# Modulation biases carried as a ninth piece of the weight stream, three waits reordered, in a two-block transformer kernel

## Chip, cores and metric

One Trainium2 chip, one core. The metric is the time of one execution on the device in microseconds (us), the median of three runs. Engine names follow the profile: PE is the matrix engine and PEld its weight load, DVE the vector engine, ACT the scalar engine, POOL and SP the two others, which here mostly start DMAs.

## The reference, cut to what matters

A sequence of 1024 tokens with 1024 channels goes through two blocks. The first has gated linear attention and a mixture of 64 experts. The second is modulated by a condition vector and holds the parts that are changed here:

```python
mod = (silu(c) @ w_ada + b_ada)              # 6 sections of 1024
sh_m, sc_m, g_m, sh_f, sc_f, g_f = split(mod, 6)
h = rmsnorm(x) * (1 + sc_m) + sh_m
z, xbc, dt_raw, q, k, v = split(h @ w_in)
y_ssd = ssd_mixer(...)                        # chunks of 64 tokens, 8 heads
y_att = chunk_attention(q, k, v, rel_bias)
x = x + g_m * (concat(y_ssd, y_att) @ w_out)
h = rmsnorm(x) * (1 + sc_f) + sh_f
x = x + g_f * conv_ffn(h, w_up, w_down)
```

In the state-space mixer each chunk of 64 tokens has masked decays inside the chunk (`y_diag`), a state of 128 x 64 per head that is carried from chunk to chunk, and the state's share of the output (`y_off`). Its result is multiplied by silu(z) and normalised.

## The kernel before, in words

The program is a row of stages. Each stage gives every engine its own list of instructions, the lists wait for each other through semaphores, and a stage ends when all engines have ended theirs. So a stage costs what its longest chain costs, and work of a later stage can't start in an earlier one, except for DMAs that were issued there.

**Modulation** (L507 to L536, L539 to L568). The product of the 1024 condition values with a section of 1024 columns of `w_ada` is spread over the long matrix stages. POOL fetches the section in eight pieces of 128x1024 (512 KB) into two buffers in turn (L524); it issues piece n once piece n-2 has been used. DVE multiplies each piece by a column of condition values and adds it to a 128x1024 sum (L532, L535). What is left is the sum over the 128 partitions, which PE makes later with a matmul against ones: `sum_to_columns` (L539) gives a section as 8 columns, one matmul of one column for each, `sum_to_rows` (L547) gives it as a row on all partitions, two matmuls of 512 columns. The bias row is added by a second matmul with one row (L543, L552) for every first one, and the bias comes by two DMAs of 4 KB that SP issues at the start of the stage (`load_bias_rows`, L565); PE waits for them before its first such matmul. Two sections at a time are summed in each of three stages:

- `back_and_logits` (L1009): the last projection of the first mixer and the router logits. After the loop over 8 token tiles DVE scales the last tile's transposed channels (`channels_out(7)`, L1151), PE then makes the last tile's logits (L1088), DVE copies them out. `router` (L1185) follows: a long chain of small DVE steps, PE makes ranks, counts and a table, and the columns of shift and scale (L542, L543), which DVE takes last (L559 to L562). SP meanwhile issues the weights of the first four experts, 12 MB, behind the bias rows. `experts` then gathers tokens by POOL and reloads weights as they become free.
- `mixer_projections` (L1705): DVE adds four pieces behind each of the last four weight splits (L1997), while PE has long runs of matmuls.
- `project_back` (L945): DVE adds one piece after each of its 16 output tiles (L1000). The columns for it are made at the start of `ffn_norm` (L2506), a stage that also takes the squares, scales four token tiles (L2546), and turns them by 32 transposes (L2576); PE waits until DVE has read the columns before it transposes.

**State space** (`state_space`, L2006). The loop runs over 8 tiles of 128 tokens, two chunks each. PE's order for tile p is: `update` (L2107, what the tile adds to the state), `off` of the first chunk (L2116), `turn(p + 1)` (L2090 to L2097: transposes of the next tile to token order and its products B by C), `diag` (L2126), `off` of the second chunk, `seg(p + 2)` (L2082, the sums of steps under the decays, for the tile after the next). DVE's order is: state times decay (L2187), state in the middle (L2190), the next tile's `by_tokens` (L2158 to L2160, which waits for `turn`), state times decay and state at the end (L2194, L2197), `to_end` (L2164, which `update(p + 1)` waits for), `within` (L2169), `weighted_steps(p + 2)` (L2152, which `seg(p + 2)` waits for), and the output in four steps (L2204, L2207, L2209, L2214). ACT takes exponentials of `seg` and copies B.

**The normalisation after attention** (`mixer_norm`, L2374). ACT and DVE sum squares, ACT takes roots, DVE inverts. PE makes both gate sections as rows (L551, L552), DVE copies each to SBUF (L2410), then scales the 8 tiles (L2412), and PE waits for all 8 before the first of 32 transposes (L2426), which ACT and DVE take out, split in a high and a low part (L174, L183).

The order inside a tile, on PE (L2137 to L2145):

```python
update(p)
off(p, 0, S, state_ready, off0_ready)
if p + 1 < TT:
    turn(p + 1)
diag(p)
off(p, 1, S_mid, mid_ready, off_ready)
if p + 2 < TT:
    seg(p + 2)
```

## Time and profile before

| what | value |
|---|---|
| median of the three runs | 2814.64 us (2814.05 to 2816.74) |
| the profiled execution's own time | 2813.97 us |
| its span, first to last instruction | 2812.2 us |
| busy: PE, PEld, DVE, ACT, POOL | 84%, 59%, 42%, 27%, 4% |
| mean granted clock of PE, as a share of 2.4 GHz | 0.913 |

The profile is of one execution. Its own time is the span and 1.8 us around it. Busy shares are means over stages with quite different limits, so they say where an engine is heavily used and not what ends a stage; for that one reads the timeline and the waits of the stage in question. A timeline row gives start, length, engine, line and operation of an instruction or of several like it in a row; in brackets stands how long the engine had been idle and who released it. `q` behind an engine's name is its sequencer, "issue" is waiting for nothing that the profile shows.

### The profile page before, as it was taken

The numbers are of one execution on the slowest core, as the hardware profiler recorded it, in microseconds if no ns is written. First come the engines' busy times: TensorE is split into PE (matmuls) and PEld (weight loads), VectorE is DVE, ScalarE is ACT, GpSimd is POOL, SyncE is SP. The second block draws the span as 40 slices with busy tenths as digits, with TensorE's granted clock in tenths as the row PEclk, the third lists the DMA queues.
The fourth block names the chain that finished last, engine by engine and source line by source line (L and its number), as shares of the span: only waits on it lengthen the run. The fifth ranks groups of instructions, "written<-read, shape, count | busy, mean of one in ns | idle before, by whom it ended". The sixth has DMA issues, their size and how long they took to land. (4 is left out here: it accounts for less than half of the span.)

```text
span 2812.2 us, 30604 instructions
## 1 busy us (share of the span) xinstructions
PE 2350.4 (84%) x11081; PEld 1650.3 (59%) x11081; DVE 1171.6 (42%) x2161; ACT 752.2 (27%) x1214; POOL 116.6 (4%) x163
## 2 busy tenths in 40 slices
PE   5999866696878778839999778889899896899897
PEld 4688633585323223316888446567688685688685
DVE  3320155554111111135343565445666623677613
ACT  3221223410000000037221125521444311344411
POOL 0000000002111111100000000000000000000000
PEclk9899978796999999969999889988999998899998
DMA  4011201345999999934123200035232323132322
GB/s 157 17 59 52 97 1 46 142 150 215 411 418 415 412 412 403 405 141 161 40 79 130 95 20 20 1 127 172 68 94 92 105 97 135 60 97 90 104 98 83
DMA packets 157346, 416.27 MB, mean 148 GB/s; under 512 B 21319, under 2 KB 66606, under 8 KB 140876
## 3 DMA queue, kind: packets, MB, share of 16 engines
q1 hardware_dynamic: 139980, 371.07, 35.4%
q0 software_dynamic: 17280, 44.07, 4.5%
q8 instruction: 52, 0.85, 0.1%
q14 instruction: 34, 0.28, 0.0%
HBM read 389.61 MB, written 45.38 MB: 155 GB/s over the span
## 5 line engine op out<-in xcount | busy, mean ns | idle before, releaser
L2619 PE MATMUL ps_up<-big_rounded,weight_ring_rounded 128*128 128x512 f32 x2112 | 496.5, 397 | 18.3 <-DVE weight_ring_rounded L2501 18.3
L2619 PEld LDWEIGHTS ps_up<-big_rounded,weight_ring_rounded 128*128 128x128 f32 x2112 | 400.2, 190 | 114.3 <-DVE weight_ring_rounded L2501 9.8
L1411 PE MATMUL ps_hid<-big,gatheredT 128*64 128x512 f32 x1024 | 260.1, 666 | 80.0 <-DMA big<-in_moe_w_dram 78.7
L2742 PE MATMUL ps_down<-weight_ring_rounded,hidden_rounded 128*128 128x512 f32 x1056 | 249.8, 399 | 24.1 <-DVE weight_ring_rounded L2501 24.1
L2501 DVE TENSOR_TENSOR weight_ring_rounded<-weight_ring,weight_ring_rounded 128x1024 fp32r<-128x1024 f32 x132 | 160.5, 1223 | 237.9 <-ACT weight_ring_rounded L2495 236.5
L2742 PEld LDWEIGHTS ps_down<-weight_ring_rounded,hidden_rounded 128*128 128x128 f32 x1056 | 201.0, 191 | 72.9 <-DVE weight_ring_rounded L2501 25.0
L1411 PEld LDWEIGHTS ps_hid<-big,gatheredT 128*64 128x64 f32 x1024 | 89.7, 153 | 249.3 <-issue 247.5
L2495 ACT ACTIVATE weight_ring_rounded<-weight_ring 128x1024 fp32r<-128x1024 f32 x132 | 138.3, 1057 | 236.9 <-DMA weight_ring<-in_w_down_dram 173.7
L360 PE MATMUL ps_mix_in<-big_rounded,weight_ring_rounded 128*128 128x512 f32 x768 | 180.3, 397 | 0.0
L360 PE MATMUL ps_gla_in<-weight_ring_rounded,big_rounded 128*128 128x512 f32 x768 | 178.6, 395 | 0.0
L315 DVE TENSOR_TENSOR weight_ring_rounded<-weight_ring,weight_ring_rounded 128x2048 fp32r<-128x2048 f32 x30 | 68.4, 2290 | 250.7 <-ACT weight_ring_rounded L310 250.5
L360 PEld LDWEIGHTS ps_mix_in<-big_rounded,weight_ring_rounded 128*128 128x128 f32 x768 | 145.8, 190 | 34.1
L360 PEld LDWEIGHTS ps_gla_in<-weight_ring_rounded,big_rounded 128*128 128x128 f32 x768 | 144.7, 188 | 33.8
L1453 DVE TENSOR_TENSOR hidden<-ps_hid,silu 128x256 f32<-128x256 f32 x32 | 13.6, 425 | 334.0 <-ACT silu L1443 334.0
L1428 PE MATMUL ps_y<-big,hiddenT 128*64 128x512 f32 x512 | 116.9, 598 | 17.9 <-ACT hiddenT L1448 17.9
L2688 DVE SCALAR_TENSOR_TENSOR up_conv<-up_raw,conv_cols,up_conv 128x512 f32<-128x512 f32 x176 | 124.5, 749 | 14.3 <-issue 13.7
L360 PE MATMUL ps_back<-weight_ring_rounded,big_rounded 128*128 128x512 f32 x384 | 92.0, 403 | 7.4 <-DVE weight_ring_rounded L315 7.4
L1443 ACT ACTIVATE silu<-ps_hid 128x256 f32<-128x256 f32 x32 | 12.3, 385 | 310.8 <-PE ps_hid L1411 310.8
L360 PE MATMUL ps_gla_in<-big_rounded,weight_ring_rounded 128*128 128x512 f32 x384 | 92.3, 403 | 2.8 <-DVE big_rounded L183 2.0
L360 PEld LDWEIGHTS ps_back<-weight_ring_rounded,big_rounded 128*128 128x128 f32 x384 | 74.2, 193 | 25.1 <-issue 7.7
L360 PEld LDWEIGHTS ps_gla_in<-big_rounded,weight_ring_rounded 128*128 128x128 f32 x384 | 73.8, 193 | 22.2 <-DVE log_gates L660 2.4
L2645 ACT COPY up_raw<-ps_up 128x512 f32<-128x512 f32 x88 | 51.8, 589 | 115.3 <-PE ps_up L2619 115.3
(415 smaller groups left out, 2840.2 us busy)
## 6 DMA issues: line engine op xcount, KB each, us to landing
big<-in_moe_w_dram SPq DMA_DIRECT2D x192, 1024.0 KB, 20.3
weight_ring<-in_w_up_dram SPq DMA_DIRECT2D x176, 256.0 KB, 2.9
weight_ring<-in_w_down_dram SPq DMA_DIRECT2D x88, 256.0 KB, 2.8
ada_piece<-in_w_ada_dram POOLq DMA_DIRECT2D x32, 512.0 KB, 4.1
weight_ring<-in_gla_w_in_dram SPq DMA_DIRECT2D x12, 1024.0 KB, 4.9
weight_ring<-in_w_in_dram SPq DMA_DIRECT2D x12, 1024.0 KB, 6.0
big<-in_x_dram SPq DMA_DIRECT2D x16, 512.0 KB, 9.1
contribution_now<-contributions SPq DMA_DIRECT2D x16, 512.0 KB, 4.8
```

What stands on the lines that cost most here:

```text
L315: dve.tensor_tensor(R(self.low[i % 2]), self.low[i % 2], rounded(self.high[i % 2]), ALU.subtract).then_inc(self.split, 1)
L360: last = pe.matmul(ps[:, n, :], view(left), view(right), start=first, stop=final)
L1411: last = pe.matmul(B.psU[rows_of_half(h), s, :].rearrange("p (w n) -> p w n", w=2), B.xT[s][:, k, rows_of_half(h)], m.w13[u][:, :, k, :], ...
L1428: last = pe.matmul(B.psY[rows_of_half(h), c, :], B.hidT[s][:, f, rows_of_half(h)], m.w2[u][:, f, c * HALF:(c + 1) * HALF], start=(f == 0), ...
L1443: return act.activation(B.sil[s][0:n, :], B.psU[0:n, s, 0:FF], ACT.Silu)
L1453: return dve.tensor_tensor(B.hid[s][0:n, :], B.psU[0:n, s, FF:2 * FF], B.sil[s][0:n, :], ALU.mult)
L2495: act.activation(R(self.high[s]), self.low[s], ACT.Copy).then_inc(self.high_made, 1)
L2501: dve.tensor_tensor(R(self.low[s]), self.low[s], rounded(self.high[s]), ALU.subtract).then_inc(self.split, 1)
L2619: last = pe.matmul(ps[:, 4 * s + n, :], R(weights[i][:, k, c * P:(c + 1) * P]), R(m.hT[j](2 * q + k)), start=(q == k == i == j == 0), stop ...
L2645: act.copy(raw[c][x][:, PAD:PAD + HALF], ps[:, 4 * s + 2 * c + x, :]).then_inc(ps_free, 1)
L2688: ins = dve.scalar_tensor_tensor(conv[c][x][:, :], raw[c][x][:, j:j + HALF], m.conv_cols[:, col(b * 2 + (j * 2 * FT + x * FT + c))], conv[ ...
L2742: last = pe.matmul(ps[:, t, c, :], u[i][:, k, t * P:(t + 1) * P], R(weights[j][:, c, :]), start=(k == i == j == 0), stop=(k == FT - 1 and ...
```

## The change

Four things are altered.

1. Each section of the modulation is now nine pieces: eight of the weights and the bias row as the ninth, which POOL loads into partition 0 of a piece buffer and DVE adds to row 0 of the sum. `load_bias_rows`, its six DMAs on SP, its buffers and the wait of PE for them are gone, and so is every second matmul of `sum_to_columns` and `sum_to_rows`. Two sections are 18 pieces: `back_and_logits` adds the last two ahead of `channels_out(7)`, `project_back` adds three at its last tile instead of one, `mixer_projections` adds five in a group instead of four.
2. In `state_space` PE makes `turn(p + 1)` before the first `off(p)`, and DVE makes `weighted_steps(p + 2)` right after the state in the middle, ahead of `by_tokens(p + 1)`.
3. In `mixer_norm` ACT copies the gates to SBUF instead of DVE, and PE waits for four scaled tiles before the first transposes and for eight before the second.
4. In `ffn_norm` PE waits for DVE's reading of the columns only before the last group of transposes, the one that writes the same bank.

```diff
@@ -506,50 +506,53 @@
...
+    STEPS = KT + 1
...
         self.used = nc.alloc_semaphore(fresh("ada_used"))
-        self.w, self.c_act, self.sections, self.sums = a["w_ada_2"][0], m.c_act, sections, sums
-        self.count = KT * len(sections)
+        self.w, self.b, self.c_act, self.sections, self.sums = a["w_ada_2"][0], a["b_ada_2"], m.c_act, sections, sums
+        self.count = self.STEPS * len(sections)
...
         for n in range(self.count):
-            k, at = n % KT, self.sections[n // KT] * D
+            k, at = n % self.STEPS, self.sections[n // self.STEPS] * D
             if n >= 2:
                 pool.wait_ge(self.used, n - 1)
-            pool.dma_start(self.piece[n % 2][:, :], self.w[k * P:(k + 1) * P, at:at + D]).then_inc(self.loaded[n % 2], 16)
+            if k < KT:
+                pool.dma_start(self.piece[n % 2][:, :], self.w[k * P:(k + 1) * P, at:at + D]).then_inc(self.loaded[n % 2], 16)
+            else:
+                pool.dma_start(self.piece[n % 2][0:1, :], self.b[0:1, at:at + D]).then_inc(self.loaded[n % 2], 16)
...
         for n in range(first, min(end, self.count)):
-            k, total = n % KT, self.sums[n // KT]
+            k, total, piece = n % self.STEPS, self.sums[n // self.STEPS], self.piece[n % 2]
             dve.wait_ge(self.loaded[n % 2], 16 * (n // 2 + 1))
             if k == 0:
-                dve.tensor_scalar(total, self.piece[n % 2][:, :], self.c_act[:, 0:1], None, ALU.mult).then_inc(self.used, 1)
+                dve.tensor_scalar(total, piece[:, :], self.c_act[:, 0:1], None, ALU.mult).then_inc(self.used, 1)
+                continue
+            dve.drain()
+            if k < KT:
+                dve.scalar_tensor_tensor(total, piece[:, :], self.c_act[:, k:k + 1], total, ALU.mult, ALU.add)\
+                    .then_inc(self.used, 1)
             else:
-                dve.drain()
-                dve.scalar_tensor_tensor(total, self.piece[n % 2][:, :], self.c_act[:, k:k + 1], total, ALU.mult, ALU.add)\
-                    .then_inc(self.used, 1)
-def sum_to_columns(pe, m, out, total, b_row):
+                dve.tensor_tensor(total[0:1, :], piece[0:1, :], total[0:1, :], ALU.add).then_inc(self.used, 1)
+def sum_to_columns(pe, m, out, total):
     for j in range(KT):
-        pe.matmul(out[:, j:j + 1], total[:, j * P:(j + 1) * P], m.ones[:, 0:1], start=True, stop=False)
-        last = pe.matmul(out[:, j:j + 1], b_row[0:1, j * P:(j + 1) * P], m.ones[0:1, 0:1], start=False, stop=True)
+        last = pe.matmul(out[:, j:j + 1], total[:, j * P:(j + 1) * P], m.ones[:, 0:1], start=True, stop=True)
     return last
-def sum_to_rows(pe, m, out, total, b_row):
+def sum_to_rows(pe, m, out, total):
     for h in range(2):
-        cols = slice(h * HALF, (h + 1) * HALF)
-        pe.matmul(out[:, h, :], m.ones[:, :], total[:, cols], start=True, stop=False)
-        last = pe.matmul(out[:, h, :], m.ones[0:1, :], b_row[0:1, cols], start=False, stop=True)
+        last = pe.matmul(out[:, h, :], m.ones[:, :], total[:, h * HALF:(h + 1) * HALF], start=True, stop=True)
     return last
@@ -560,12 +563,6 @@
...
-def load_bias_rows(sp, a, rows, sections, arrived):
-    for i, section in enumerate(sections):
-        sp.dma_start(rows[0:1, i * D:(i + 1) * D], a["b_ada_2"][0:1, section * D:(section + 1) * D]).then_inc(arrived, 16)
...
@@ -997,7 +994,7 @@
...
                 dve.tensor_tensor(resid[:, t, cols], x, resid[:, t, cols], ALU.add).then_inc(added, 1)
-                mod.add(dve, n, n + 1)
+                mod.add(dve, n, n + 1 if n + 1 < 2 * TT else mod.count)
                 if n == 4:
...
@@ -1166,6 +1163,7 @@
...
                     add(0, t + 3)
+            mod.add(dve, 2 * TT, mod.count)
             channels_out(TT - 1)
...
@@ -1214,14 +1212,12 @@
...
         summed_before, diffed = sem("summed_before"), sem("diffed")
-        ada_rows = sb("ada_bias_rows", [1, 2 * D])
         psm = ctx.enter_context(nc.psum_tensor("ps_mod", [P, 2 * KT], F32))
-        ada_arrived, ada_summed = sem("ada_bias"), sem("ada_summed")
+        ada_summed = sem("ada_summed")
         block = ctx.enter_context(nc.Block())
...
         def _(sp):
-            load_bias_rows(sp, a, ada_rows, (0, 1), ada_arrived)
             for h in range(2):
...
@@ -1234,9 +1230,8 @@
...
             pe.matmul(psc[:, :], m.ones[:, :], total[:, :], start=True, stop=True).then_inc(ranked, 1)
-            pe.wait_ge(ada_arrived, 32)
             for i, section in enumerate((m.gate_mix, m.gate_ffn)):
-                last = sum_to_columns(pe, m, psm[:, i * KT:(i + 1) * KT], section, ada_rows[0:1, i * D:(i + 1) * D])
+                last = sum_to_columns(pe, m, psm[:, i * KT:(i + 1) * KT], section)
                 if i == 0:
...
@@ -1994,7 +1989,7 @@
...
                 m.ring.make_low(dve, 2 * FIRST + i)
-                mod.add(dve, 4 * (i - 8), 4 * (i - 7))
+                mod.add(dve, 5 * (i - 8), 5 * (i - 7))
...
@@ -2136,9 +2131,9 @@
...
                 update(p)
-                off(p, 0, S, state_ready, off0_ready)
                 if p + 1 < TT:
                     turn(p + 1)
+                off(p, 0, S, state_ready, off0_ready)
                 diag(p)
...
@@ -2188,6 +2183,8 @@
...
                 dve.tensor_tensor(S_mid[:, :, :], by_head(psU[:, 0, :]), tmp[:, :, :], ALU.add).then_inc(mid_ready, 1)
+                if p + 2 < TT:
+                    weighted_steps(p + 2)
                 if p + 1 < TT:
...
@@ -2198,8 +2195,6 @@
...
                     within(p + 1)
-                if p + 2 < TT:
-                    weighted_steps(p + 2)
                 dve.wait_ge(off_ready, p + 1)
...
@@ -2380,14 +2375,10 @@
...
             sem(n) for n in ("y_summed", "y_meaned", "y_rooted", "y_normed", "catT_ready", "catT_free", "catT_high"))
-        ada_rows = sb("ada_gate_rows", [1, 2 * D])
         psg = ctx.enter_context(nc.psum_tensor("ps_gates", [P, 2, 2, HALF], F32))
-        ada_arrived, ada_summed = sem("ada_gate_bias"), sem("ada_gates_summed")
+        ada_summed = sem("ada_gates_summed")
         block = ctx.enter_context(nc.Block())
-        @block.sync
-        def _(sp):
-            load_bias_rows(sp, a, ada_rows, (2, 5), ada_arrived)
         y = m.z
...
@@ -2397,6 +2388,9 @@
...
             inverse_rms(act, None, ss[:, :], root[:, :], None, HALF, squares, roots)
+            for i, gate in enumerate((m.gate_mix, m.gate_ffn)):
+                act.wait_ge(ada_summed, i + 1)
+                act.activation(gate[:, :].rearrange("p (h n) -> p h n", h=2), psg[:, i], ACT.Copy)
             high_from_banks(act, m.cat[0], gain, ps, ps_ready, high_made, SH // 2)
...
@@ -2405,21 +2399,18 @@
...
             inverse_rms(None, dve, None, root[:, :], inv[:, :], HALF, squares, roots)
-            for i, gate in enumerate((m.gate_mix, m.gate_ffn)):
-                dve.wait_ge(ada_summed, i + 1)
-                dve.tensor_copy(gate[:, :].rearrange("p (h n) -> p h n", h=2), psg[:, i])
             for t in range(TT):
...
         def _(pe):
-            pe.wait_ge(ada_arrived, 32)
             for i, total in enumerate((m.gate_mix, m.gate_ffn)):
-                sum_to_rows(pe, m, psg[:, i], total, ada_rows[0:1, i * D:(i + 1) * D]).then_inc(ada_summed, 1)
-            pe.wait_ge(normed, TT)
+                sum_to_rows(pe, m, psg[:, i], total).then_inc(ada_summed, 1)
             for n in range(SH):
                 k, half = n // 2, n % 2
+                if n < 2:
+                    pe.wait_ge(normed, 4 * half + 4)
                 if n >= 4:
...
@@ -2512,14 +2503,12 @@
...
             sem("h_" + n) for n in ("sums", "meaned", "rooted", "scaled", "turned", "made", "high", "x3_stored"))
-        ada_rows = sb("ada_ffn_rows", [1, 2 * D]) if h == 0 else None
-        ada_arrived, ada_summed, ada_read = sem("h_ada_bias"), sem("h_ada_summed"), sem("h_ada_read")
+        ada_summed, ada_read = sem("h_ada_summed"), sem("h_ada_read")
         block = ctx.enter_context(nc.Block())
...
             if h == 0:
-                load_bias_rows(sp, a, ada_rows, (3, 4), ada_arrived)
                 sp.dma_start(m.x3_dram.rearrange("(t p) d -> p t d", p=P), m.b3).then_inc(stored, 16)
...
@@ -2565,13 +2554,13 @@
...
             if h == 0:
-                pe.wait_ge(ada_arrived, 32)
                 for i, total in enumerate(m.ffn_sums):
-                    last = sum_to_columns(pe, m, ps[:, KT - 1, i * KT:(i + 1) * KT], total, ada_rows[0:1, i * D:(i + 1) * D])
+                    last = sum_to_columns(pe, m, ps[:, KT - 1, i * KT:(i + 1) * KT], total)
                 last.then_inc(ada_summed, 1)
-                pe.wait_ge(ada_read, 1)
             pe.wait_ge(scaled, TH)
             for k in range(KT):
+                if h == 0 and k == KT - 1:
+                    pe.wait_ge(ada_read, 1)
                 for t in range(TH):
...
```

## Rows read from the trace of the kernel before

**Rows 1.** Stretches: PE, PEld, DVE, ACT, POOL busy us, PEclk, DMA share, GB/s.
```profile
680.00:682.00 2.00, 0.29 (x2) 0.21 (x1) 1.04 (x5) 0.00 (x0) 0.00 (x0) 0.50 0.96 379
700.00:1300.00 600.00, 450.14 (x1988) 184.21 (x1984) 126.91 (x243) 96.69 (x209) 69.68 (x70) 0.90 0.90 364
1561.50:1653.50 92.00, 67.35 (x536) 37.31 (x536) 71.61 (x125) 9.41 (x18) 0.00 (x0) 0.81 0.15 57
1653.50:1815.70 162.20, 130.52 (x1152) 100.72 (x1152) 79.69 (x304) 88.76 (x224) 0.00 (x0) 0.96 0.06 17
```

**Rows 2.** State space: waits (us in total, times, longest); instructions of the state's tile.
```profile
DVE x_dt L2158 <- PE ps_small L2097: 13.0, 8, 2.4
...
L2187 DVE TENSOR_TENSOR ssd_tmp<-ssd_state,decays x8: 685/693/694, 1568.3 to 1647.3; 128x512 f32<-128x512 f32 x8
```

**Rows 3.** Timeline, second token tile: start, us, engine, line, [idle before <-releaser].
```profile
1579.99 0.69 DVE L2187 TENSOR_TENSOR ssd_tmp<-ssd_state,decays 128x512 f32<-128x512 f32 x1
...
1581.56 0.66 PE L2090 MATMUL ps_tokens<-ident,big 128*128 128x128 f32 x4
...
1582.87 0.69 DVE L2158 TENSOR_TENSOR x_dt<-ps_tokens,dt 128x512 f32<-128x512 f32 x1 [1.41 <-PE ps_small L2097]
...
1583.83 1.08 PE L2116 MATMUL ps_off<-ssd_mid,big 128*64 128x256 f32 x4
...
1587.83 1.97 PE L2082 MATMUL ps_seg<-big,own_after 64*64 64x512 f32 x4 [2.92 <-DVE big L2152]
...
1590.78 0.69 DVE L2187 TENSOR_TENSOR ssd_tmp<-ssd_state,decays 128x512 f32<-128x512 f32 x1
1591.73 1.97 PE L2116 MATMUL ps_off<-ssd_state,big 128*64 128x256 f32 x4
```

**Rows 4.** Timeline, the normalisation after attention.
```profile
1817.64 1.12 PE L551 MATMUL ps_gates<-gate_mix,ones 128*128 128x512 f32 x2 [2.74 <-DMA ada_gate_rows<-in_b_ada_dram]
...
1820.65 0.20 DVE L216 RECIPROCAL y_inv<-y_root 128x8 f32<-128x8 f32 x1 [1.11 <-ACT y_root L213]
...
1824.41 2.08 PE L551 MATMUL ps_gates<-gate_ffn,ones 128*128 128x512 f32 x2
...
1833.67 3.25 DVE L2412 TENSOR_SCALAR big<-big,y_inv 128x512 f32<-128x512 f32 x8
1836.97 6.60 PE L2426 MATMUL ps_catT<-ident,big 128*128 128x128 f32 x32 [4.48 <-DVE big L2412]
```

**Rows 5.** Timeline, router logits, router, first expert pair.
```profile
640.93 6.94 PE L1088 MATMUL ps_back_tiles<-w_router,x_channels 128*128 128x72 f32 x32
...
641.18 1.29 DVE L1151 TENSOR_TENSOR x_channels<-ps_back_tiles,ffn_norm_cols 128x512 f32<-128x512 f32 x2 [0.69 <-PE ps_back_tiles L1080]
...
680.33 0.17 DVE L559 COPY shift_mix<-ps_mod 128x8 f32<-128x8 f32 x1 [4.53 <-PE ps_mod L543]
...
688.05 1.97 PE L1398 MATMUL ps_xT<-ident,gathered 128*128 128x128 f32 x8 [7.76 <-DMA gathered<-normed_tokens,gather_now]
```

**Rows 6.** Timeline, pieces of the modulation weights, two stages.
```profile
628.27 0.53 POOL L524 DMA_DIRECT2D ada_piece<-in_w_ada_dram  x1 [3.27 <-DVE gate_ffn L535]
...
635.34 1.28 DVE L535 SCALAR_TENSOR_TENSOR gate_ffn<-ada_piece,c_act,gate_ffn 128x1024 f32<-128x1024 f32 x1 [0.59 <-DMA ada_piece<-in_w_ada_dram]
...
1941.55 0.53 POOL L524 DMA_DIRECT2D ada_piece<-in_w_ada_dram  x1 [2.40 <-DVE ada_sum L535]
1942.71 1.28 DVE L535 SCALAR_TENSOR_TENSOR ada_sum<-ada_piece,c_act,ada_sum 128x1024 f32<-128x1024 f32 x1
...
1945.61 1.28 DVE L535 SCALAR_TENSOR_TENSOR ada_sum<-ada_piece,c_act,ada_sum 128x1024 f32<-128x1024 f32 x1 [0.24 <-DMA ada_piece<-in_w_ada_dram]
```

**Rows 7.** Timeline, the normalisation ahead of the feed-forward part.
```profile
1948.96 0.58 PE L542 MATMUL ps_h<-ones,ada_sum 128*128 128x1 f32 x2 [5.91 <-DMA ada_ffn_rows<-in_b_ada_dram]
...
1950.70 2.74 DVE L2546 TENSOR_SCALAR big<-big,h_inv 128x1024 f32<-128x1024 f32 x4
...
1966.03 5.25 PE L2576 MATMUL ps_h<-ident,big 128*128 128x128 f32 x32 [0.58 <-DVE scale_ffn L562]
```

## The prediction

> **What bounds the kernel now.** I read the stretches of the span first, to see which stages keep an engine or the DMA engines full. From 700 to 1300 us, the experts, the DMA share is 0.90 at 364 GB/s [rows 1]: that stage ends when its weights are in, so it only moves as a whole, by as much as its first pair starts earlier or later. The state-space stage keeps no engine full, PE 67 of 92 us and DVE 72 of 92 [rows 1], so waits set its end. Then I read who waited for whom in that stage, and then the timelines of the stages that the change touches, for the one question of which wait ends last. The state space is DVE's chain with one hole in each tile [rows 2, 3]. The two normalisations and the router are PE's chains of sums for the modulation, with DVE ready and waiting [rows 4, 5, 7]. None of these lies beside other work: the next stage can't start, so a microsecond off their chains is one off the total.
>
> **State space.** DVE's period for a tile is 1590.78 - 1579.99 = 10.79 us. In it DVE idles 1.41 us before the next tile's tokens, because PE makes `turn` only after the first `off` [rows 3]; over all tiles this wait is 13.0 us, 8 times, longest 2.4 [rows 2]. With `turn` first, and with the 0.6 us of `weighted_steps` put into the hole, tokens are asked for later and are ready sooner. What is late next? PE waited 2.92 us for `weighted_steps` before `seg`, and `update` of the next tile stands behind `seg` in PE's list [rows 3]. With the steps made some 5 us earlier, `seg` follows the second `off`, which ended at 1583.83 + 1.08 = 1584.91, and is done by about 1586.9 even at 1.97 us; `update` can then start with its operand, at about 1586.6 to 1586.9 in the same tile's time, and is done before 1589, two microseconds before DVE needs it at 1591.5. `turn` behind it takes 1.3 us (1581.56 to 1582.87) and is early as well, and `off` after it is needed only 4 us later. So DVE never waits: its period is 10.79 less 1.41, less 0.08 that a start from idle costs against two operations in a row, 9.30 us. Tile starts run from 1568.3 to 1647.3 today, 79.0 us for seven periods [rows 2]. New: five of 9.30; the first I put at 10.3, since its `update` comes late whatever the order; the seventh at 8.7, having no steps to make. That is 65.5, and 13.5 us less. Bounds: 12.4, the listed 13.0 less the 0.6 that lies ahead of the first tile, and 14.2, with nothing late in the first tile.
>
> **Normalisation after attention.** Today PE starts the gate sums at 1817.64, after a wait for the bias DMA, and ends them 4.48 us before 1836.97, at 1832.49: eight matmuls, mostly at 2.0 us each as the row at 1824.41 shows, the first at 1.1 [rows 4]. Four remain. The wait was worth about 1.7 us (the same wait in rows 7 is 1948.96 less the stage's start at 1947.2, 1.8 us), so the sums start at 1815.9 and end at 1823.9 at 2.0 us each, or at 1820.2 at 1.06. DVE had its inverses at 1820.85 [rows 4] and no longer copies gates; its 8 scalings of 3.25 us end at 1824.2, four of them at 1822.5. ACT's two copies, about 1.1 us each, are done before the first transpose is out. So transposes start at 1823.9 instead of 1836.97, and what follows moves with them: 13.1 us less. If the sums run at the full level, DVE's scalings end last, and DVE goes on at 1824.2 where it began to take out transposes 14.6 us later: bounds 12.7 and 14.6. I take 13.1, because PE ran at the slower pace for 12 us of back-to-back matmuls here.
>
> **Router and logits.** DVE is done with its own chain at 675.8 and then waits 4.53 us until 680.33 for PE's columns [rows 5]. Without eight matmuls per section, at 0.52 us each (rows 7 show 32 in the 16.5 us from 1948.96 to 1965.45), PE has the columns more than 8 us sooner, so the whole wait goes: 4.5 us less. The six bias DMAs leave SP's queue; the two here stood ahead of the experts' weights, which start a little sooner. Against that, two more pieces stand ahead of `channels_out(7)`. The seventeenth is issued when the fifteenth is used, at 635.34 + 1.28 + 0.2 = 636.8; a landing takes 1945.61 - 1941.55 = 4.1 us [rows 6], so it is added from 641.0 to 642.3. The bias is issued at 640.8; a landing of 4 KB is bounded above by PE's whole idle time of 2.74 us [rows 4], I take 2, so 642.8. Its add has one row but 1024 columns: the nearest row has 1.28 us for 1024 columns [rows 6], the other end is next to nothing; I take 1.28, to 644.1. `channels_out` then ends at 645.4 and not 642.5 [rows 5]; PE has its last but one logits until 644.4, half of 6.94 us after 640.93, so the last ones are 1.1 us late. With a landing of 7.1 us (628.27 to 635.34 [rows 6]) this is 3.4; at the other end 0.
>
> The first pair starts when its tokens are gathered, 7.4 us after the last scale at 680.7 [rows 5]. That gather was issued just after the preloaded weights had landed: the DMA share is still 0.96 from 680 to 682 [rows 1]. Now it is issued about 3.4 us sooner, at 680, into that tail, so part of the 4.5 is lost again. Bounds 0 and 3.4; I take 1.0, as the tail is only some 2 us.
>
> **Tail of `project_back`.** Pieces 16 and 17 follow at the last tile. Piece 16 is issued when piece 14 is used, 1942.71 + 1.28 + 0.3 = 1944.3, lands 4.1 later and is added until 1949.7, where the stage's DVE work ended at 1946.89 [rows 6]. The bias is issued at 1947.2, in by 1949.2 to 1949.9, added until 1951.2: 4.3 us more, nothing beside it. By the Trainium skill (DMA: Bandwidth & Descriptors, Anatomy of one DMA, SWDGE (gpsimd) path) a DMA costs 2.0 us and its bytes at 436 KB per us, so 3.2 for a piece and 2.0 for the bias; by these estimates the tail would be about 3.6 us longer, not 4.3; the trace has 4.1 where the page gives 3.2. Bounds from rows: 3 (the two adds and a short wait) and 7.3 (a landing of 7.1). In the middle of the three stages the extra piece hides under PE's matmuls, as does the group of five in `mixer_projections`; without that cover each would cost 1.3 us.
>
> **Normalisation ahead of the feed-forward part.** PE's 32 one-column matmuls start at 1948.96 and end at 1965.45; the transposes start at 1966.03 after DVE's reading [rows 7]. Now the start is 1.8 us sooner and the sums take 16.5 / 2 = 8.3, DVE's scalings (ended 1953.44) are in, and the transposes follow at once, with the reading of the columns beside them. In the stage's old time they start at 1947.2 + 8.3 = 1955.5: 10.5 us less. If the sums ran twice as fast, the scalings would bound it: 12.5 less. At the other end, 9.5, DVE's reading stays in the chain.
>
> **Sum.** -13.5 - 13.1 - 4.5 + 1.1 + 1.0 + 4.3 - 10.5 = -35.2 us. The profiled execution took 2813.97 us, so 2778.8; the median of the runs is 0.7 above it, and I give 2779.
>
> **Rivals.** (a) *Late pieces.* Landings of 7.1 us at both tails: +2.3 at the logits and +3.0 in `project_back`, 2784. For it: the row at 635.34; against: the last piece of `project_back`, issued at 1941.55, took 4.1. Chance 0.14. (b) *PE's slower level all through the state space.* After its wait of 2.92 us PE took 1.97 us for `seg` and 1.97 for the next `off`, where the same `off` takes 1.08 else [rows 3]. If the new order left PE at 1.2 GHz throughout, a tile would cost it (1584.91 - 1581.56) x 1.8 = 6.1 for `turn`, `diag` and `off`, 2.0 for the first `off` and 3.9 for `seg` and `update` (1587.83 to 1591.73): 12 us against DVE's 9.3, so 7 x 2.7 = 19 us back, 2798. Against it: PE's idle time in a tile falls from over 3 us to about 2, and the mean level of the stage was 0.81 [rows 1]. The Trainium skill (TensorE: Matmul & The Clock Gate, HAM oscillation: how this bites in real kernels) tells of kernels where waits between short bursts put PE back to half rate every time; by that rule this rival is the likely one, and the trace agrees with it for the part of each tile behind the wait. Chance 0.06. (c) *Slower than before: the low level goes on into attention.* Attention has PE busy 130.5 of 162 us at a level of 0.96 [rows 1]. At 0.5 all through, that is 130.5 x 0.96 / 0.5 = 251 us, 89 more, and 2868. It turns the forecast to slower once about half the stage is run so. Against it: it follows the state space today and has 0.96. Chance 0.02. (d) *The reordering does nothing*, as another wait takes the place of the one for `turn`: `update` behind `seg`, at the same time as now. Then 13.5 come back: 2792. Against it: `seg` has its operand 5 us sooner. Chance 0.04. The forecast has 0.74.
>
> **Numbers.** The forecast's terms at their ends give 2771 and 2787 with no rival; (a) is inside. The range is 2771 to 2788 and leaves out (b), (c), (d), 0.12 in all. About 0.2%, 5.6 us, is what a measurement can tell from no change. Only (c) or several unseen losses get there: faster 0.96, same 0.02, slower 0.02.
>
> **What would show it.** DVE's period in the state space near 9.3 us and no wait before L2158 from the second tile on; if (b) holds, `off` rows of 1.9 us and DVE waiting for `ps_ends`. Four gate matmuls, and L2412's transposes some 8 us after the stage's start. No wait of DVE before L559 in the router, and the first expert's transposes about 2 us sooner. Two DMA waits at the end of `project_back` and the stage about 4 us longer. The first transposes of `ffn_norm` 8.4 us after its start. Wrong would be a shorter total with one of these stages unchanged, or a change of more than 3 us in a stage that is not named here.

## The result and the profile after

The changed kernel takes 2777.24 us (median of 4 runs, 2776.95 to 2777.86); the kernel before, on the same chip, 2814.35 us. The ratio is 0.9871, with a 95% interval of 0.9853 to 0.9888: 37 us less. The profiled execution took 2777.17 us with a span of 2775.3 us, where before had 2812.2.

By stage, between the same points of the two traces (us; each from start to start in the timelines; the stages that the change leaves alone are the last line):

| stage | before | after | change | predicted |
|---|---|---|---|---|
| logits, from the last tile's `x_normed` to the last copy | 9.94 | 10.97 | +1.0 | +1.1 |
| router, from its first maximum to the copy of `shift_mix` | 31.66 | 27.52 | -4.1 | -4.5 |
| from there to the first expert's transposes | 7.72 | 9.96 | +2.2 | +1.0 |
| state space, first to last tile | 79.04 | 65.43 | -13.6 | -13.5 |
| normalisation after attention, to `project_back`'s first matmul | 35.05 | 21.35 | -13.7 | -13.1 |
| `project_back`, from its first matmul | 96.23 | 100.45 | +4.2 | +4.3 |
| normalisation ahead of the feed-forward part | 33.63 | 21.61 | -12.0 | -10.5 |
| all else (2812.24 and 2775.29 less the lines above) | 2518.97 | 2518.00 | -1.0 | 0 |

The last line hides parts of both signs: 881.8 us against 880.2 from the first expert's transposes to the first tile of the state space, and 829.3 against 831.3 from the feed-forward part's first matmul to the end. Over all the traces of this document the first takes from 876.0 to 881.8 us and the second from 829.3 to 833.8, with no order by kernel, so neither difference can be laid to the change.

The state space. The stretches of the changed kernel, in the columns of [rows 1]: the state-space stage, attention behind it, and then the first three tiles of the state space one by one.

```profile
1561.90:1640.40 78.50, 56.21 (x538) 33.41 (x538) 70.89 (x125) 9.40 (x18) 0.00 (x0) 0.92 0.18 67
1640.40:1802.60 162.20, 130.34 (x1153) 100.62 (x1153) 79.60 (x304) 88.72 (x225) 0.00 (x0) 0.96 0.06 17
...
1568.65:1578.67 10.02, 10.02 (x106) 6.10 (x106) 8.70 (x17) 1.96 (x4) 0.00 (x0) 1.00 0.72 267
1578.67:1587.95 9.28, 6.48 (x79) 3.83 (x75) 8.71 (x16) 0.98 (x2) 0.00 (x0) 1.00 0.01 2
1587.95:1597.23 9.28, 6.34 (x52) 3.67 (x49) 8.71 (x16) 0.60 (x1) 0.00 (x0) 0.82 0.00 0
```

DVE's work is what it was (70.89 us against 71.61 in [rows 1]); the stage is shorter because DVE no longer waits. PE needs less time for the same matmuls, as its mean level went from 0.81 to 0.92. The third tile has a level of only 0.82 and still the period of 9.28: PE has slack now, and a slower stretch of it no longer shows. Only the first tile is full on PE (10.02 of 10.02 us). The waits of the same stage, and the tile that answers to [rows 3]:

```profile
PE ps_ends L2102 <- DVE x_to_end L2159: 12.1, 6, 2.5
...
DVE ssd_mid L2185 <- PE ps_ends L2102: 0.8, 1, 0.8
```

```profile
1578.67 0.69 DVE L2182 TENSOR_TENSOR ssd_tmp<-ssd_state,decays 128x512 f32<-128x512 f32 x1
...
1580.04 0.68 DVE L2147 TENSOR_TENSOR big<-own_upto,adt 128x512 f32<-128x512 f32 x1
...
1580.64 0.69 DVE L2153 TENSOR_TENSOR x_dt<-ps_tokens,dt 128x512 f32<-128x512 f32 x1
...
1581.19 1.08 PE L2077 MATMUL ps_seg<-big,own_after 64*64 64x512 f32 x4
...
1584.32 1.13 PE L2102 MATMUL ps_ends<-x_to_end,b_tokens 64*128 64x256 f32 x8 [2.06 <-DVE x_to_end L2159]
```

The steps (L2147) are now ahead of `x_dt`, `seg` follows with no wait and at 1.08 us where it took 1.97, and PE waits for DVE, not DVE for PE: the one wait of any length that DVE has left is 0.8 us, in the first tile. PE is hardly idle for less time than before: 2.80 us in this tile (9.28 less 6.48) against 2.92 in the tile of [rows 3] (10.79 less 7.87), but in two parts, 2.06 and 0.74, and the mean level in it is 1.00 where it was 0.82.

The normalisation after attention, where [rows 4] showed the sums:

```profile
1802.59 1.96 PE L555 MATMUL ps_gates<-gate_mix,ones 128*128 128x512 f32 x4 [1.02 <-PEq L2216]
...
1804.38 1.88 PE L555 MATMUL ps_gates<-gate_ffn,ones 128*128 128x512 f32 x4
...
1807.61 3.25 DVE L2403 TENSOR_SCALAR big<-big,y_inv 128x512 f32<-128x512 f32 x8
...
1809.33 1.12 PE L2417 MATMUL ps_catT<-ident,big 128*128 128x128 f32 x4 [3.07 <-DVE big L2403]
```

A row of two counts one float32 matmul, which the trace holds as two. The sums are done 3.67 us after the stage's start, PE then idles 3.07 us, and DVE's scalings release the transposes. The tails, where [rows 5, 6, 7] showed the pieces and the columns; first the logits, then `project_back` and the normalisation behind it:

```profile
640.43 0.50 POOL L527 DMA_DIRECT2D ada_piece<-in_b_ada_dram  x1 [3.33 <-DVE gate_ffn L539]
...
640.79 1.28 DVE L539 SCALAR_TENSOR_TENSOR gate_ffn<-ada_piece,c_act,gate_ffn 128x1024 f32<-128x1024 f32 x1 [0.64 <-DMA ada_piece<-in_w_ada_dram]
642.40 1.21 DVE L542 TENSOR_TENSOR gate_ffn<-ada_piece,gate_ffn 1x1024 f32<-1x1024 f32 x1 [0.33 <-DMA ada_piece<-in_b_ada_dram]
```

```profile
1920.06 0.50 POOL L527 DMA_DIRECT2D ada_piece<-in_b_ada_dram  x1 [2.21 <-DVE ada_sum L539]
1921.48 1.28 DVE L539 SCALAR_TENSOR_TENSOR ada_sum<-ada_piece,c_act,ada_sum 128x1024 f32<-128x1024 f32 x1 [1.71 <-DMA ada_piece<-in_w_ada_dram]
1922.85 1.21 DVE L542 TENSOR_TENSOR ada_sum<-ada_piece,ada_sum 1x1024 f32<-1x1024 f32 x1
...
1924.39 6.96 PE L548 MATMUL ps_h<-ones,ada_sum 128*128 128x1 f32 x32 [8.44 <-PEq L942]
...
1931.20 5.64 PE L2565 MATMUL ps_h<-ident,big 128*128 128x128 f32 x32
```

The add with one row (L542) costs 1.21 us, hardly less than the 1.28 of a multiply and add over 128 rows (L539). In `project_back` there is 1.71 us of waiting for piece 16 and 1.28 and 1.21 of adding, 4.2 in all. The columns then start with the stage and take 6.96 us for 16 matmuls, 0.44 each, where 32 took 16.5, and the transposes follow with no read between. In the kernel before, full matmuls (L542) and one-row matmuls (L543) took turns, and from either start to the next it was 0.51 us, at a granted clock of 0.50 as now:

```profile
1949.47 0.58 PE L543 MATMUL ps_h<-ones,ada_ffn_rows 1*128 1x1 f32 x2
...
1949.98 0.59 PE L542 MATMUL ps_h<-ones,ada_sum 128*128 128x1 f32 x2
...
1950.50 0.58 PE L543 MATMUL ps_h<-ones,ada_ffn_rows 1*128 1x1 f32 x2
```

The experts' gather, and the first transposes behind it:

```profile
679.84 1.08 POOL L1453 DMA_INDIRECT gathered<-normed_tokens,gather_now  x1 [38.90 <-DVE gather_now L1586]
...
686.84 1.97 PE L1393 MATMUL ps_xT<-ident,gathered 128*128 128x128 f32 x8 [12.87 <-DMA gathered<-normed_tokens,gather_now]
```

```profile
679.00:681.00 2.00, 0.00 (x0) 0.00 (x0) 0.91 (x1) 0.00 (x0) 1.08 (x1) 0.50 1.03 410
681.00:683.00 2.00, 0.00 (x0) 0.00 (x0) 0.00 (x0) 0.00 (x0) 1.48 (x2) 0.50 1.06 105
```

Issued at 679.84, it is used 7.0 us later: at its issue the DMA engines are full of preloaded weights, and stay so for 3 us more. In the kernel before the gather was issued at 683.27, with the preload in (a DMA share of 0.13 from 682 to 684), and used 4.8 us later.

### The profile page after: what moved, and what is told of

Same layout as the page of the kernel before. It is cut to its first block and busy times, and to the rows that moved or that the text cites. A ratio compares the mean times of both kernels' runs of the same rounds, so it can differ in the third digit from the quotient of the medians.

```text
span 2775.3 us, 30471 instructions
## 1 busy us (share of the span) xinstructions
PE 2312.4 (83%) x11009; PEld 1627.8 (59%) x11009; DVE 1175.2 (42%) x2165; ACT 753.6 (27%) x1216; POOL 119.5 (4%) x169
## 5 line engine op out<-in xcount | busy, mean ns | idle before, releaser
L1448 DVE TENSOR_TENSOR hidden<-ps_hid,silu 128x256 f32<-128x256 f32 x32 | 13.6, 424 | 335.4 <-ACT silu L1438 335.4
L1438 ACT ACTIVATE silu<-ps_hid 128x256 f32<-128x256 f32 x32 | 12.3, 383 | 311.5 <-PE ps_hid L1406 311.5
```

The lines of the kernel that those rows point to most:

```text
L1438: return act.activation(B.sil[s][0:n, :], B.psU[0:n, s, 0:FF], ACT.Silu)
L1448: return dve.tensor_tensor(B.hid[s][0:n, :], B.psU[0:n, s, FF:2 * FF], B.sil[s][0:n, :], ALU.mult)
```

## The experiments

Runs of one kernel on different chips, and the same stage in different executions, lie a few us apart, so each edit is read first in the stage it touches, and its total second. In each group the kernel before ran on the same chip: 2815.9 us beside the first four, 2816.0 beside all others.

### The state space: which of the two moves does it

`ss_steps` is the kernel before with only the steps moved up:

```diff
                 dve.tensor_tensor(S_mid[:, :, :], ...).then_inc(mid_ready, 1)
+                if p + 2 < TT:
+                    weighted_steps(p + 2)
...
                     within(p + 1)
-                if p + 2 < TT:
-                    weighted_steps(p + 2)
```

> The kernel before with one edit: weighted_steps(p + 2) moved up, turn left where it was. Theory 'steps': the hole before the next tile's tokens comes from seg standing ahead of update in PE's list and waiting for the steps; with the steps early, update, off and turn all come 3 us sooner, and the move of turn adds nothing. Then this run alone has a tile period near 9.3 us and 13 to 13.6 us less in the stage, about 2801 in all. Theory 'turn', the one of the prediction: the hole is due to off ahead of turn, and the steps only fill 0.6 us of it; then the period stays near 10.2 and the gain is 4 to 6 us, about 2809.

Measured: 2805.68 us (2803.12 to 2807.4), ratio 0.9968, interval 0.9956 to 0.9979: 10 us less than before, and not some 14, the forecast of theory 'steps'. `ss_turn` is the kernel before with only `turn` moved:

```diff
                 update(p)
-                off(p, 0, S, state_ready, off0_ready)
                 if p + 1 < TT:
                     turn(p + 1)
+                off(p, 0, S, state_ready, off0_ready)
```

> The kernel before with turn(p + 1) moved ahead of the first off alone. Theory 'steps': seg still waits for the late steps and update comes as late as before, so turn ends about 1 us sooner in a tile and 2 where off ran at half level: the wait before x_dt falls from 13.0 to about 5 us in total, gain 7 to 9 us, about 2806. Theory 'turn': the hole of 1.4 us is off's 1.1 us, so nearly all of it goes: gain over 9, about 2803.

Measured: 2805.82 us (2801.85 to 2810.67), ratio 0.9971, interval 0.9958 to 0.9983. The totals can't tell the two moves apart; the starts of the tiles (each the start of L2187's or L2182's row in the timeline) can:

| kernel | periods of the seven tiles, us | sum |
|---|---|---|
| before | 11.73, 10.79, 12.11, 10.94, 10.94, 12.18, 10.35 | 79.04 |
| after | 10.02, 9.28, 9.27, 9.28, 9.63, 9.28, 8.67 | 65.43 |
| steps alone | 11.13, 9.28, 9.28, 9.27, 9.29, 9.63, 8.67 | 66.55 |
| `turn` alone | 12.76, 9.91, 9.92, 9.78, 9.28, 11.08, 8.68 | 71.41 |

With the steps alone every tile from the second on has the period of the changed kernel: 55.4 us for the six in both, where the kernel before has 67.3. The whole remainder is in the first tile. That one scatters with PE's level at the start of the loop: in the traces of this document the changed kernel's order takes from 9.9 us in it (at a granted clock of 1.00) to 12.2 (0.84), and the order before 11.7 (0.86) and 13.5 (0.75). At 1.00 in both, the steps alone take 11.1 us and both moves 9.9 to 10.1 (three traces), and the wait of 0.9 us for tokens below is in this tile: here `turn` first is worth about 1 us. So the orders are better compared from the second tile on: the steps alone give all 11.9 us, and `turn` alone gives 8.7 of them (58.7 us). The waits say more: DVE's and PE's longest between the first and the last tile's start, and that stretch; first `ss_steps`, then `ss_turn`:

```profile
DVE x_dt L2158 <- PE ps_small L2097: 0.9, 1, 0.9
...
PE ps_ends L2107 <- DVE x_to_end L2164: 12.6, 7, 2.5
...
1567.90:1634.50 66.60, 50.19 (x474) 28.68 (x470) 60.47 (x106) 6.87 (x14) 0.00 (x0) 0.95 0.12 42
```

```profile
DVE x_dt L2158 <- PE ps_small L2097: 3.5, 5, 1.4
DVE ssd_mid L2190 <- PE ps_ends L2107: 3.2, 2, 2.8
...
PE ps_seg L2082 <- DVE big L2152: 13.0, 6, 3.0
...
1564.90:1636.40 71.50, 56.34 (x506) 32.86 (x502) 60.88 (x106) 6.86 (x14) 0.00 (x0) 0.85 0.10 35
```

In `ss_steps` `turn` still stands behind the first `off`, and DVE no longer waits for it, since `seg` and `update` ahead of it are done sooner. In `ss_turn` 2.8 us of DVE's 3.2 before `ssd_mid` are in the first tile, where the changed kernel's own code waits up to 2.8 us too (`after_again`, below). The 3.5 us for tokens are the order's: PE still waits 13.0 us for the steps, `update` still stands behind `seg`, and behind that wait it can run at the lower level, as here in the second tile:

```profile
1584.67 1.07 PE L2082 MATMUL ps_seg<-big,own_after 64*64 64x512 f32 x4 [2.06 <-DVE big L2152]
...
1585.68 1.98 PE L2107 MATMUL ps_ends<-x_to_end,b_tokens 64*128 64x256 f32 x8
```

against 1.13 us for the same rows in the changed kernel. From the second tile on, DVE waits for tokens in four tiles of `ss_turn`, with periods of 9.91, 9.92, 9.78 and 11.08 us, and `update` took from 1.67 to 2.08 us ahead of each of these waits. In the other two `update` took 1.14 and 1.13 us, DVE does not wait, and the periods are 9.28 and 8.68. So where PE is at the full level, `turn` first takes the hole away as well.

`seg_later` tries a third way: the kernel before, with DVE's order untouched, and on PE `update` ahead of `seg`, so that `seg`'s late operand does not hold up `update`.

```diff
                 update(p)
+                if p and p + 1 < TT:
+                    seg(p + 1)
                 off(p, 0, S, state_ready, off0_ready)
...
                 off(p, 1, S_mid, mid_ready, off_ready)
-                if p + 2 < TT:
-                    seg(p + 2)
```

> The kernel before with one edit on PE alone: seg(p + 2) moved from the end of tile p to right behind update(p + 1) in the next tile; DVE's late steps and the late turn stay. If the hole before the tokens comes from update standing in the list behind a seg that waits for the steps, this alone removes it as ss_steps did: state space from first to last tile start 66 to 68 us instead of 79.0, total 2803 to 2805. If the hole is due to the first off ahead of turn, at most a quarter of it goes: 76 us, 2813.

Measured: 2804.39 us (2802.24 to 2807.29), ratio 0.9960, interval 0.9945 to 0.9974; 72.7 us from the first to the last tile, 6.3 less, where the two theories had 66 to 68 and 76. The first tile took 13.3 us; from the second on it is 59.4, 7.9 less than before. PE's wait for the steps is gone from its list of waits, yet DVE still waits for tokens. Its waits, then `seg` in a tile without such a wait, and `seg`, `off` and the wait in the third tile:

```profile
DVE x_dt L2158 <- PE ps_small L2097: 5.2, 4, 1.6
```

```profile
1573.99 1.08 PE L2082 MATMUL ps_seg<-big,own_after 64*64 64x512 f32 x4
...
1583.27 1.80 PE L2082 MATMUL ps_seg<-big,own_after 64*64 64x512 f32 x4
...
1585.00 1.97 PE L2116 MATMUL ps_off<-ssd_state,big 128*64 128x256 f32 x4
...
1588.20 0.69 DVE L2158 TENSOR_TENSOR x_dt<-ps_tokens,dt 128x512 f32<-128x512 f32 x1 [0.52 <-PE ps_small L2097]
```

One of the four waits is in the first tile, the others are in the third, fifth and seventh. Ahead of these three `seg` took 1.80, 1.97 and 1.97 us, and the periods are 9.89, 10.97 and 10.32; in the other tiles from the second on `seg` took 1.08, and the periods are 9.28, 9.28 and 9.63, as in the changed kernel. Here too the hole is left only where PE is at the lower level.

So three different edits take the hole away in the tiles where PE works at the full level behind its wait, and the early steps take it away in the others as well. The kernel before has both the late `seg` and the lower level: ahead of the wait of 1.41 us in [rows 3] `seg` took 1.97 us and `update` 1.69. At the 1.07 and 1.13 us that they take in its first tile, `turn` would have ended some 1.46 us sooner, more than DVE waited. That is an estimate from these rows, as no run holds the level fixed; so how much of the 11.9 us belongs to the order by itself, and how much to the level that came with it, is not shown.

### The ninth piece without the new orders

`ninth_only` is the changed kernel with the state space, DVE's copying of the gates, the one wait of PE for all scalings and the place of the read wait as they were before:

```diff
@@ mixer_norm, ACT
-            for i, gate in enumerate((m.gate_mix, m.gate_ffn)):
-                act.wait_ge(ada_summed, i + 1)
-                act.activation(gate[:, :].rearrange(...), psg[:, i], ACT.Copy)
@@ mixer_norm, DVE, ahead of its scalings
+            for i, gate in enumerate((m.gate_mix, m.gate_ffn)):
+                dve.wait_ge(ada_summed, i + 1)
+                dve.tensor_copy(gate[:, :].rearrange(...), psg[:, i])
@@ mixer_norm, PE
+            pe.wait_ge(normed, TT)
...
-                if n < 2:
-                    pe.wait_ge(normed, 4 * half + 4)
@@ ffn_norm, PE
                 last.then_inc(ada_summed, 1)
+                pe.wait_ge(ada_read, 1)
...
-                if h == 0 and k == KT - 1:
-                    pe.wait_ge(ada_read, 1)
```

> The changed kernel with the state-space order, ACT's copies of the gates, the split wait for scaled tiles and the place of the wait for the columns' reading as before: only the ninth piece is left. If the row matmuls of the gates run at the full level as in the changed kernel (four in 4.3 us): gate stage 10 us shorter, feed-forward norm 11.5 shorter, tail of project_back 4.1 longer, router 4 shorter of which 1 to 4 are lost in the experts: 2793 to 2796. If the sums are at half level here: 2 to 3 us more, 2797.

Measured: 2795.57 us (2788.49 to 2801.7), ratio 0.9923, interval 0.9907 to 0.9939: about 20 us of the 37 are the ninth piece alone, and 18 by the stages of the table. Its state space takes 81.3 us against the 79.0 of the kernel before, 1.8 of the difference in the first tile. The gate sums take 3.67 us here too. From their end to the transposes it needs 6.91 us where the changed kernel needs 3.07, and from there to `project_back` 13.97 where that needs 14.64, so the ACT copies and the split wait are worth some 3.2 us. The read of the columns stands between them and the transposes again, 0.58 us. The tail of `project_back` costs the same, 100.7 us.

### The gate sums: wait, clock or rows

The four sums of the changed kernel take 3.67 us, 0.92 each, where I had taken 2.0. Two things left with the bias: PE's wait for its DMA and the one-row matmuls. `gate_wait` brings back the wait alone, on rows that nobody reads:

```diff
+        @block.sync
+        def _(sp):
+            for i, section in enumerate((2, 5)):
+                sp.dma_start(tiny[0:1, ...], a["b_ada_2"][0:1, ...]).then_inc(tiny_in, 16)
...
+            pe.wait_ge(tiny_in, 32)
             for i, total in enumerate((m.gate_mix, m.gate_ffn)):
                 sum_to_rows(pe, ...)
```

> The changed kernel with two idle 4 KB loads by SP at the start of mixer_norm, for which PE waits before the gate sums, as before the change; no one-row matmuls. Theory 'wait': PE's idle time ahead of the sums is what put them at half level before; then the four matmuls take about 7.4 us (2 x 3.67) and start 1.7 us later. Theory 'rows': the one-row matmuls did; then they take 3.7 us, only the start is 1.7 later. As DVE's scalings end at +8.3 us either way, the stage grows by 1 us at most (theory 'wait') or not at all: 2777 to 2779.

`gate_rows` brings back the one-row matmuls alone, on a row of zeros:

```diff
+                for h in range(2):
+                    pe.matmul(psg[:, i, h, :], m.ones[:, :], total[...], start=True, stop=False)
+                    last = pe.matmul(psg[:, i, h, :], m.ones[0:1, :], zeros[0:1, ...], start=False, stop=True)
-                sum_to_rows(pe, m, psg[:, i], total).then_inc(ada_summed, 1)
```

> The changed kernel with every gate sum followed by a matmul of one row (a row of zeros) as before, and no wait for a DMA. Theory 'rows': PE falls to half level a few us into the sums and the eight matmuls take 13 to 15 us as before: gates at +14, stage 7 us longer, about 2784. Theory 'wait': eight matmuls at full level, 7.4 to 8.5 us, stage about 1 us longer, 2778.

One run of each: 2779.25 and 2785.09 us. The sums of `gate_wait` and the level over them, then those of `gate_rows`:

```profile
1807.01 2.66 PE L555 MATMUL ps_gates<-gate_mix,ones 128*128 128x512 f32 x4 [2.90 <-DMA tiny_row<-in_b_ada_dram]
1809.46 2.94 PE L555 MATMUL ps_gates<-gate_ffn,ones 128*128 128x512 f32 x4
...
1807.00:1812.40 5.40, 5.39 (x10) 2.32 (x11) 3.92 (x12) 3.58 (x7) 0.00 (x0) 0.68 0.01 2
```

```profile
1801.72 1.13 PE L2416 MATMUL ps_gates<-gate_mix,ones 128*128 128x512 f32 x2 [1.98 <-POOL zero_row L2385]
1802.78 1.39 PE L2417 MATMUL ps_gates<-zero_row,ones 1*128 1x512 f32 x2
1804.09 2.08 PE L2416 MATMUL ps_gates<-gate_mix,ones 128*128 128x512 f32 x2
...
1804.10:1816.20 12.10, 12.10 (x14) 3.08 (x14) 3.63 (x10) 2.37 (x3) 0.00 (x0) 0.50 0.00 0
```

With the rows of zeros the level falls in the second matmul and stays at 1.2 GHz for 12.1 us in which PE is never idle: 14.46 us for the sums, as before (14.85). With the wait alone it falls too, to 0.68 on average, and the four sums take 5.40 us, between the 3.7 and 7.4 of the two theories. In the changed kernel, with neither, the granted clock over the sums is 1.00. So the lower level of [rows 4] can come with the wait, but with the one-row matmuls it lasted through: with them went their own time and half of that of the full ones. PE had also waited 1.98 us for the zeros here, so what made the level fall and what kept it down were not told apart, and which property of a one-row matmul matters is not shown.

`gate_wait` has one more surprise. Its stage is shorter than that of the changed kernel, 20.1 us to `project_back`'s first matmul against 21.35 (21.3 to 21.5 in the six traces with this code), though its sums end later. The stretch of its transposes, and below it the one of the changed kernel's:

```profile
1812.20:1817.70 5.50, 4.70 (x33) 3.33 (x31) 4.78 (x10) 5.16 (x9) 0.00 (x0) 1.00 0.00 0
```

```profile
1809.30:1816.60 7.30, 6.73 (x32) 6.09 (x32) 5.71 (x10) 4.55 (x7) 0.00 (x0) 0.56 0.00 0
```

In the changed kernel PE has idled for 3.07 us when the transposes come, and does them at 0.56; here it comes to them straight from the sums, and does them at 1.00. So ending the sums sooner than the scalings seems to have a price of its own, about 1.6 us less the 0.4 by which the transposes start sooner. `gate_wait` is one execution, and nothing was run to use it.

### The router and the gather

`router_twice` makes each section's columns twice, so that PE is as late as before:

```diff
-                last = sum_to_columns(pe, m, psm[...], section)
+                for again in range(2):
+                    last = sum_to_columns(pe, m, psm[...], section)
```

> The changed kernel with the router's columns made twice (each of the 16 one-column matmuls issued two times, the second over the first). The router stage should be as long as before the change again, about 4 us longer. Theory 'moves as a whole': the experts start and end 3 to 4 us later, 2780 to 2781. Theory 'absorbed': the experts end where their weights end, whose first loads don't move, and most of it vanishes: 2777 to 2778.

Measured: 2782.36 us (2778.3 to 2785.82), ratio 0.9881, interval 0.9865 to 0.9897. The router takes 31.47 us again, and from `shift_mix` to the first transposes 7.80, where the changed kernel has 9.96: of the 4.0 us saved in the router, 2.2 are lost at the gather. Whether the remaining 1.8 us reach the end isn't shown: the total is above the forecasts of both theories, its runs overlap with those of `after_again` below, and the experts and what follows them up to the state space took 880.2 us here and 881.8 in the changed kernel, well within their scatter.

`gather_free` takes away what the gather runs into: the second pair's `w2`, two of the twelve preloaded transfers, is issued only once the first gather has landed (`load_second` issues `w2`, and `load_expert` with `False` the rest).

```diff
-                load_expert(sp, m, a, 1 + h * PAIRS, 2 + h)
+                load_expert(sp, m, a, 1 + h * PAIRS, 2 + h, False)
...
+            sp.wait_ge(gathered[0], 16)
+            for h in range(2):
+                load_second(sp, m, a, 1 + h * PAIRS, 2 + h)
             with sp.Fori(0, ITERS - 1) as i:
```

> The changed kernel with the last two of the twelve preloads (w2 of the second expert pair, 2 MB) issued after the first gather has landed instead of in the router. If the first gather is late because it shares the DMA engines with the preloads' tail, the time from DVE's last step in the router to the first expert's transposes falls from 9.96 to about 7.8 us, and the experts start and end 2.2 us sooner: 2775. If it is late for another reason (POOL's own path), nothing changes: 2777.

Measured: 2778.55 us (2776.18 to 2781.88), ratio 0.9869, interval 0.9852 to 0.9885.

```profile
681.12 1.08 POOL L1459 DMA_INDIRECT gathered<-normed_tokens,gather_now  x1 [38.93 <-DVE gather_now L1595]
...
685.85 1.97 PE L1399 MATMUL ps_xT<-ident,gathered 128*128 128x128 f32 x8 [10.60 <-DMA gathered<-normed_tokens,gather_now]
```

The gather lands 4.7 us after its issue instead of 7.0, and the step from `shift_mix` takes 7.68 us. The same holds across the traces: from issue to use it is 7.0 to 8.0 us where the gather is issued into the whole preload, and 4.7 to 5.3 where it is issued later or the two transfers are held back. That the late landing comes from the preload in flight is shown; that it is worth 2.3 us of the total is not, as the expected 2775 was missed and the medians differ by less than the runs do.

### The tails: two pieces ahead

The tails cost 4.2 and 1.0 us because the last pieces and the bias are added behind the last tile. `ahead_both` adds four pieces before `project_back`'s loop and two early in the router logits, so that the bias falls inside the loops:

```diff
+            mod.add(dve, 0, 4)
             for n in range(2 * TT):
...
-                mod.add(dve, n, n + 1 if n + 1 < 2 * TT else mod.count)
+                mod.add(dve, n + 4, n + 5)
...
             add(0, 1)
+            mod.add(dve, 0, 2)
...
-                mod.add(dve, 2 * t, 2 * t + 1)
+                mod.add(dve, 2 * t + 2, 2 * t + 3)
...
-                mod.add(dve, 2 * t + 1, 2 * t + 2)
+                mod.add(dve, 2 * t + 3, 2 * t + 4)
...
-            mod.add(dve, 2 * TT, mod.count)
             channels_out(TT - 1)
```

> The changed kernel with pieces added ahead of the loops: four in project_back, where DVE is idle for 26 us before the first tile, two in back_and_logits; so none is left behind the last tile. If the chain of piece landings is the whole cost of the ninth pieces, project_back is 5 to 6 us shorter than in the changed kernel (100.5 to about 95 us from its first matmul to the next stage) and the logits 0.7 to 1 us earlier: 2771. If the last tile's own chain ends at the same time as the pieces did before the change, only 4.2 come back: 2772 to 2773.

Measured: 2769.99 us (2768.96 to 2772.03), ratio 0.9838, interval 0.9822 to 0.9855. `project_back` takes 94.47 us, 6.0 less than in the changed kernel and 1.8 less than before; the logits' last tile takes 9.94 us again, as before. The bias is added while PE still has a tile to do:

```profile
1909.41 1.21 DVE L542 TENSOR_TENSOR ada_sum<-ada_piece,ada_sum 1x1024 f32<-1x1024 f32 x1
...
1914.88 1.41 PE L548 MATMUL ps_h<-ones,ada_sum 128*128 128x1 f32 x6 [2.54 <-PEq L942]
```

### The changed kernel again, and both improvements

`after_again` is the changed kernel with nothing edited, on the chip of `seg_later`.

> The changed kernel unaltered, beside the others on the same chip: 0.985 to 0.989 of the kernel before. Its stages' times say what scatters between executions: state space 65.4, router to gather 9.5 to 10.9, first half of the feed-forward part 410 to 413.

Measured: 2781.51 us (2776.27 to 2785.5), ratio 0.9869, interval 0.9851 to 0.9887: the same ratio, from times that spread by 9 us. Its profiled execution took 2785.5 us. The logits' tail, the router, `project_back` and both normalisations agree with the table above within 0.2 us; the gather's step takes 10.92 us against 9.96 and the state space 67.48 against 65.43 (65.4 was expected), and of what the change leaves alone the first 558 us are 1.6 us longer and the first half of the feed-forward part 2.8. The whole difference in the state space is the first tile:

```profile
1571.47:1583.52 12.05, 12.05 (x108) 6.67 (x106) 8.78 (x16) 1.97 (x4) 0.00 (x0) 0.85 0.53 196
```

PE is busy all through it, so here the level counts in full: 0.85 and 12.05 us against 1.00 and 10.02, with 2.78 us of DVE waiting for the first `update` against 0.82. From the second tile on the period is 9.28 in both.

`best` joins `ahead_both` and `gather_free`; its diff is the two above.

> The changed kernel with both improvements: pieces ahead of the loops and the last preloads after the first gather. 6 us in project_back, up to 1 at the logits and 2.3 at the first gather: 8 to 9 us below the changed kernel on the same chip, ratio to before about 0.984. If the experts absorb the earlier start, 6 to 7 below.

Measured: 2769.24 us (2766.59 to 2769.87), ratio 0.9830, interval 0.9815 to 0.9844: faster than both kernels. Its step at the gather takes 7.99 us and its `project_back` 94.45. It is 12.3 us below `after_again` on the same chip, where 8 to 9 were expected; as the runs of `after_again` spread by 9 us, the surplus isn't read. Beyond `ahead_both` it gains nothing that these runs can tell.

## Why the prediction was right, and where it was not

The total came out 1.8 us below the forecast of 2779 and inside its range. The errors of the terms are of both signs (+1.2 at the gather, -1.5 in the last normalisation), and one execution differs from another by several us, so a distance of 1.8 is in part luck and says less than the table of stages does. One sum in the prediction is uneven: with the logits at 3.4, the gather at 3.4, the tail at 7.3 and the rest at the ends given, the upper end is 2789 and not 2787.

- **State space.** Size right: -13.6 for -13.5, and the model of the periods (10.3, five of 9.30, 8.7) measured 10.02, five of 9.27 to 9.63, 8.67. The step that failed is the first: DVE idles "because PE makes `turn` only after the first `off`". With `turn` in its old place and only the steps early, the hole is gone from the second tile on; `turn` first alone gives 8.7 of the 11.9 us there, and on top of the early steps it adds about 1 us, in the first tile. The chain that ended late was PE's wait for the steps, then `seg`, `update`, `off` and `turn` behind it, with PE at the lower level for part of it. The prediction had that wait, but as what would be late next, and it priced the level only as a rival. That the first tile came out at 10.02 for 10.3 is luck, as it scatters by 2 us.
- **Normalisation after attention.** Total -13.7 for -13.1. The mis-sized term is the sums at 2.0 us each: they took 0.92, at the full level. The reason given, that PE ran at the slower pace for 12 us of back-to-back matmuls, took the pace for one of the place. With neither the wait nor the one-row matmuls ahead the sums ran at 1.00; brought back, the one-row matmuls behind a short wait gave 0.50 for 12.1 us, and the wait alone 0.68. The total hardly moved: the scalings became the last to end, the bound that the text gave as next, and part of that gain was lost again where the transposes, after PE's idle 3.07 us, took until `project_back` 14.64 us instead of 14.04.
- **Router.** -4.1 for -4.5. The wait went as forecast, and doubling the columns brings back 4.0 of it.
- **Gather.** +2.2 for +1.0. The mechanism is right and this term was mis-sized: I took a tail of 2 us at the end of the preload, and the DMA engines were full for 3 us after the issue and busy for longer.
- **Logits.** +1.0 for +1.1: the landing of the bias was at most 1.97 us (642.40 - 640.43) and its add 1.21, as assumed; the piece before it was added from 640.79, forecast 641.0. By the Trainium skill (DMA: Bandwidth & Descriptors, Anatomy of one DMA, SWDGE (gpsimd) path) a DMA of 4 KB would be estimated at 2.0 us. The trace agrees: at most 1.97 here, and 1.8 as the median of the four.
- **Tail of `project_back`.** +4.2 for +4.3, by the terms given.
- **Normalisation ahead of the feed-forward part.** -12.0 for -10.5. The mis-sized term is "16.5 / 2": the 16 matmuls that stay take 6.96 us and not 8.3. Half of the old time was indeed theirs, 0.51 us each, but by themselves they take 0.44, at the same granted clock of 0.50; why is not shown. The scalings end at 1930.62, 0.6 us before the transposes: both bounds were close.
- **Rivals.** (a) The pieces' landings were 4.1 us (median over the kernel), and neither tail was longer than forecast. (b) PE waited 2 us in six tiles, ahead of `update`, and the mean level of the stage rose to 0.92. The reason given against this rival did not hold: PE's idle time in a tile stayed at 2.8 us. The rule of the Trainium skill (TensorE: Matmul & The Clock Gate, HAM oscillation: how this bites in real kernels), by which waits between bursts put PE back to half rate each time, is told there of waits of some 3 to 5 us. With the 2.06 us here it does not come out in most tiles; the tile at 0.82 shows that the level can fall, and that DVE's period covers it. (c) Attention took 162.2 us at 0.96, as before. (d) The tiles did get shorter.
- **Nothing unnamed moved.** All other stages together changed by 1.0 us, less than they vary between executions (the first half of the feed-forward part took from 410.5, in the changed kernel, to 413.4 us in kernels that leave it alone).
